# Attention heads in pairs, and latent scores as fp32r products of split parts

## The edit

Queries and keys: the compressed queries (`c_cqw`) are projected first instead of last, so their mean square is taken while the other jobs run. The up-projection of the latent queries is done in 128-column groups (two heads' 64-wide parts, four heads' 32-wide parts) instead of 96 columns for each head, and one rotation matmul replaces four. Keys are turned two tiles at a time into wider stores. No key tile is padded with zeros any more: keys of 64 features stand twice, in rows 0 to 63 and in rows 64 to 127, and the two heads of a pair use one half each. The latent keys and queries are each split into an fp32r part and the fp32r rest; the rope part is laid out in 96 rows (rounded, rest, rounded for the keys; rounded, rounded, rest for the queries), so that one product gives its three terms. A head's latent score is then four fp32r matmuls per 512 keys instead of two fp32 ones.

Index and sparse scores: the two heads of a pair are issued in turn, with 64 rows each. The sparse stage no longer uses the class shared with the latent one: it works on pairs, has two sets of buffers for the probabilities, takes the halo rows (16) first, and computes their values with 8 query columns in place of 2.

```diff
@@ -215,9 +215,9 @@
     k.c_vgc = add("vgc", kb=8, after=k.c_qkc)
     k.c_out = [add(f"out{h}", kb=(192, 8)[h]) for h in range(2)]
     k.c_kv = add("kv", kb=56)
+    k.c_cqw = add("cqw", after=k.c_out[1])
     k.c_aq = add("aq", after=k.c_out[1])
-    k.c_iq = add("iq", after=k.c_out[1])
-    k.c_cqw = add("cqw")
+    k.c_iq = add("iq")
     k.c_gate = [add(f"gate{h}") for h in range(4)]
     k.c_ba, k.c_bb = add("ba"), add("bb")
...
-    jobs = [(k.c_aq, b, aqT) for b in range(4)] + [(k.c_iq, b, iqT) for b in range(4)] + [(k.c_cqw, b, cqT) for b in range(2)]
+    jobs = [(k.c_cqw, b, cqT) for b in range(2)] + [(k.c_aq, b, aqT) for b in range(4)] + [(k.c_iq, b, iqT) for b in range(4)]
     NJ = len(jobs)
-    k.w.freed[k.c_aq], k.w.freed[k.c_iq], k.w.freed[k.c_cqw] = (mm, 4), (mm, 8), (iw_mm, 2)
+    k.w.freed[k.c_cqw], k.w.freed[k.c_aq], k.w.freed[k.c_iq] = (iw_mm, 2), (mm, 6), (mm, 10)
+    KEY_BANKS = ((4, 5, 0), (6, 7, 1))
+    ON_RANK_BANKS, PARTS_BANKS = (3, 2, 4, 5), (0, 1, 6, 7)
+    two = lambda b: banks[:, b, 0:2 * OWN].rearrange("p (b t) -> p b t", b=2)
     with nc.Block() as block:
         @block.sync
...
-            pool.wait_ge(zeroed, 7)
-            pool.memset(k.kr_pad[:, :], 0.0).then_inc(blank, 1)
-            pool.wait_ge(blank, 1)
-            for half in range(2):
-                other = slice(64 - 64 * half, 128 - 64 * half)
-                for g in range(2):
-                    pool.memset(k.ak_pad[other, 2 * g + half, :], 0.0).then_inc(blank, 1)
-                    pool.wait_ge(blank, 3 * half + g + 2)
-                pool.memset(k.ik_pad[other, half, :], 0.0).then_inc(blank, 1)
-                pool.wait_ge(blank, 3 * half + 4)
...
+            for c, (dst, src) in enumerate(((qn[:, 0:2, :], two(6)), (qn[:, 2:4, :], two(7)), (qr[:, :, :], two(0)))):
+                act.wait_ge(lat, c + 1)
+                nc.scalar.activation(dst, src, ACT.Copy).then_inc(lat_st, 1)
+            for n in range(NT // 2):
+                tok = slice(2 * n * P, (2 * n + 2) * P)
+                ak, ik, kr = KEY_BANKS[n % 2]
+                act.wait_ge(turned, 3 * n + 1)
+                nc.scalar.activation(k.ckv_hi[:, tok], banks[:, ik, 2 * P:4 * P], ACT.Copy).then_inc(by_act, 1)
+                act.wait_ge(turned, 3 * n + 2)
+                nc.scalar.activation(k.k_rope[:, tok], banks[0:96, kr, 0:2 * P], ACT.Copy).then_inc(by_act, 1)
+                act.wait_ge(turned, 3 * n + 3)
+                nc.scalar.activation(k.akT[:, :, tok].rearrange("p g (i t) -> p i g t", i=2), banks[:, ak, :].rearrange("p (i g t) -> p i g t", i=2, g=2),
+                                     ACT.Copy).then_inc(by_act, 1)
+            for c, b in enumerate(ON_RANK_BANKS):
+                first = 4 * (c // 2) + c % 2
+                act.wait_ge(qa_mm, 2 * (c // 2) + 2)
+                nc.scalar.activation(k.qa_hi[:, first:first + 3:2, :], two(b), ACT.Copy).then_inc(qa_st, 1)
+            for c, b in enumerate(PARTS_BANKS):
+                act.wait_ge(parts_mm, 2 * (c // 2) + 2)
+                nc.scalar.activation(k.q_rope[:, 2 * c:2 * c + 2, :], two(b)[0:96], ACT.Copy).then_inc(parts_st, 1)
...
+            def turn_keys(n):
+
+                ak, ik, kr = KEY_BANKS[n % 2]
+                tr = lambda out, src: nc.tensor.transpose(out, src, k.ident[:, :])
+                if n >= 2:
+                    pe.wait_ge(by_act, 3 * (n - 1))
+                    pe.wait_ge(by_dve, 3 * (n - 1))
+                for i in (2 * n, 2 * n + 1):
+                    tr(banks[:, ik, (i % 2) * P:(i % 2 + 1) * P], ik2[:, i, :])
+                    ins = tr(banks[:, ik, (2 + i % 2) * P:(3 + i % 2) * P], kv[:, i, C_CKV:C_CKV + P])
+                ins.then_inc(turned, 1)
+                for i in (2 * n, 2 * n + 1):
+                    ins = tr(banks[0:96, kr, (i % 2) * P:(i % 2 + 1) * P], kr3[:, i, :])
+                ins.then_inc(turned, 1)
+                for i in (2 * n, 2 * n + 1):
+                    for g in range(2):
+                        ins = tr(banks[:, ak, ((i % 2) * 2 + g) * P:((i % 2) * 2 + g + 1) * P], ak4[:, i, g * P:(g + 1) * P])
+                ins.then_inc(turned, 1)
+
+            job(0)
+            job(1)
             w = k.w.view(k.c_cqw)
             pe.wait_ge(spread, 1)
             for c, (rows, lhs) in enumerate(((P, lambda kb: k.nT[:, kb, HALO:OWN]), (16, lambda kb: nH[:, kb, :]))):
                 for kb in range(KB):
                     ins = nc.tensor.matmul(banks[0:rows, 4 + c, 0:8], lhs(kb), w[:, kb, 256:264], start=(kb == 0), stop=(kb == KB - 1))
                 ins.then_inc(iw_mm, 1)
+            job(2)
+            pe.wait_ge(zeroed, 6)
+            pe.wait_ge(cqn, 1)
+            for b in range(2):
+                ins = nc.tensor.matmul(banks[:, 6, 0:OWN], ones[:, :], cqs[:, b, :], start=(b == 0), stop=(b == 1))
+            ins.then_inc(sum_mm, 1)
+            for j in range(3, 9):
+                job(j)
+            pe.wait_ge(vec_in, 16 * 6)
+            rotate(0)
+            job(9)
+            pe.wait_ge(cqn, 3)
+            for g in range(4):
+                for b in range(2):
+                    ins = nc.tensor.matmul(banks[:, 6 + g // 2, (g % 2) * OWN:(g % 2 + 1) * OWN], wuq[:, b, P * g:P * g + P], cqT[:, b, :],
+                                           start=(b == 0), stop=(b == 1))
+                if g % 2:
+                    ins.then_inc(lat, 1)
+            pe.wait_ge(st, 9)
+            for r in range(2):
+                for b in range(2):
+                    ins = nc.tensor.matmul(banks[:, 0, r * OWN:(r + 1) * OWN], wuq[:, b, 512 + P * r:512 + P * r + P], cqT[:, b, :],
+                                           start=(b == 0), stop=(b == 1))
+            ins.then_inc(lat, 1)
             rotate(1)
-            pe.wait_ge(zeroed, 7)
-            pe.wait_ge(sums, 1)
-            for b in range(2):
-                ins = nc.tensor.matmul(banks[:, 4, 256:256 + OWN], ones[:, :], cqs[:, b, :], start=(b == 0), stop=(b == 1))
-            ins.then_inc(mm, 1)
-            def turn_keys(tiles):
-                for i in tiles:
-                    own_bank, other_bank = 2 + 2 * (i % 2), 3 + 2 * (i % 2)
-                    tr = lambda out, src: nc.tensor.transpose(out, src, k.ident[:, :])
-                    if i >= 2:
-                        pe.wait_ge(by_act, 2 * (i - 1))
-                        pe.wait_ge(by_dve, 4 * (i - 1))
-                    for g in range(2):
-                        ins = tr(banks[:, own_bank, g * P:(g + 1) * P], ak4[:, i, g * P:(g + 1) * P])
-                    ins.then_inc(turned, 1)
-                    tr(banks[:, other_bank, 0:P], ik2[:, i, :])
-                    tr(banks[:, other_bank, P:2 * P], kv[:, i, C_CKV:C_CKV + P])
-                    ins = tr(banks[0:96, other_bank, 2 * P:3 * P], kv[:, i, C_KR - 64:C_KR + 32])
-                    ins.then_inc(turned, 1)
-
-            pe.wait_ge(st, NJ)
+            pe.wait_ge(ready, 1)
+            pe.wait_ge(copies, 4)
+            pe.wait_ge(lat_st, 3)
+            pe.wait_ge(late, 1)
+            turn_keys(0)
+            turn_keys(1)
             pe.wait_ge(late, 2)
-            pe.wait_ge(ready, 1)
-            pe.wait_ge(copies, 6)
-            pe.wait_ge(sums, 3)
-            turn_keys(range(4))
-            for h in range(8):
-                if h >= 2:
-                    pe.wait_ge(lat_st, h - 1)
-                for b in range(2):
-                    ins = nc.tensor.matmul(banks[0:96, h % 2, 0:OWN], wuq[:, b, 96 * h:96 * h + 96], cqT[:, b, :], start=(b == 0), stop=(b == 1))
-                ins.then_inc(lat, 1)
-            turn_keys(range(4, NT))
-            pe.wait_ge(lat_st, 8)
-            pe.wait_ge(late, 2)
-            for c in range(4):
-                if c >= 2:
-                    pe.wait_ge(late, c + 1)
-                nc.tensor.matmul(banks[0:96, 6 + c % 2, 0:2 * OWN], rot[0:96, 1, 0:96], qf[0:96, 2 * c:2 * c + 2, :].rearrange("p b t -> p (b t)"),
-                                 start=True, stop=True).then_inc(rotd, 1)
-            for h in range(8):
-                if h >= 2:
-                    pe.wait_ge(qa_st, h - 1)
-                nc.tensor.matmul(banks[:, h % 2, 0:OWN], wukT[:, h, :], qf[0:64, h, :], start=True, stop=True).then_inc(qa_mm, 1)
+            nc.tensor.matmul(banks[:, 2, 0:2 * OWN], rot[:, 1, :], qr[:, :, :].rearrange("p b t -> p (b t)"), start=True, stop=True).then_inc(rotd, 1)
+            turn_keys(2)
+            turn_keys(3)
+            for g in range(4):
+                if g == 0:
+                    pe.wait_ge(late, 3)
+                if g == 2:
+                    pe.wait_ge(by_act, 9)
+                    pe.wait_ge(by_dve, 9)
+                for e in range(2):
+                    rows = slice(64 * e, 64 * e + 64)
+                    ins = nc.tensor.matmul(banks[:, ON_RANK_BANKS[2 * (g // 2) + e], (g % 2) * OWN:(g % 2 + 1) * OWN],
```

(196 more changed lines are left out.)

272 lines of the change are left out of this document (130 added, 142 removed).

## The computation

```python
a_q = apply_rope(a_q.reshape(b, s, A_HEADS, A_HEAD_DIM), cos_a, sin_a, A_ROT_DIM)
i_q = apply_rope(i_q.reshape(b, s, IDX_HEADS, IDX_DIM), ...) * (IDX_DIM ** -0.5)
i_k = apply_rope(rmsnorm(i_k, idx_k_norm_g[l])[:, :, None, :], ...)[:, :, 0, :]
# index scores, then the mask of the 256 best keys
dots = jnp.einsum('bqhd,bsd->bqhs', qib, ki)
iscore = jnp.einsum('bqh,bqhs->bqs', wib, jax.nn.relu(dots))
iscore = jnp.where(causal, iscore, -jnp.inf)
_, idx = lax.top_k(iscore, topk)
sc = jnp.einsum('bqgrd,bqkgd->bqgrk', qg, ksel) * scale
p = jax.nn.softmax(sc, axis=-1)
o = jnp.einsum('bqgrk,bqkgd->bqgrd', p, vsel)
# latent attention
c_q = rmsnorm(b_cq, q_a_norm_g[l])
q_b = jnp.einsum('bsr,rhd->bshd', c_q, w_uq[l])
c_kv = rmsnorm(b_ckv, kv_a_norm_g[l])
k_nope = jnp.einsum('bsr,rhd->bshd', c_kv, w_uk[l])
sc = (jnp.einsum('bqhd,bshd->bhqs', q_nope, k_nope)
      + jnp.einsum('bqhd,bsd->bhqs', q_rope, k_rope)) * scale
```

## Baseline

| what | before |
|---|---|
| timed, median of 3 | 1203.58 us |
| profiled execution, its own time | 1214.44 us |
| span of the slowest core (core 5) | 1212.7 us |
| spans of the 8 cores | 1179.9 to 1212.7 us |
| mean granted TensorE clock of the cores | 0.906 to 0.934 |
| PE busy, share of the span | 1079.8 us (89%) |
| DVE busy | 567.3 us (47%) |
| ACT busy | 432.7 us (36%) |
| one count of the bit search, DVE, 128x1024 | 1.28 us |
| one row of latent logits, DVE, 128x1024 | 1.23 us |
| one exponential, ACT, 128x1024 | 1.14 us |
| one store of turned probabilities, ACT, 128x512 | 0.60 us |

### Its profile

How to read it: one execution, slowest core, us unless ns; L and a number is a source line. 1 busy time by engine, 2 the same in 40 slices (tenths; PEclk the granted TensorE clock), 3 DMA queues, 4 the chain that set the end, 5 groups by cost and what they waited for, 6 DMA issues and landing times. The chain is left out here.

```text
span 1212.7 us, 16643 instructions; the slowest of 8 cores (1179.9 to 1212.7 us)
## 1 busy us (share of the span) xinstructions
PE 1079.8 (89%) x6584; PEld 878.5 (72%) x6584; DVE 567.3 (47%) x1136; ACT 432.7 (36%) x912; POOL 91.6 (8%) x164
## 2 busy tenths in 40 slices
PE   3689999997999998999799999779998599689997
PEld 2558789986899887965578888653576467689963
DVE  0613347453133836257737754464678842223311
ACT  2522443463422446246512322133566243023310
POOL 2000030000003000020032121100000000001100
PEclk8899989997998998999999999767788698789999
DMA  8800100011100003153031105600011110478861
GB/s 273 286 1 16 55 1 1 1 71 69 49 22 1 1 1 111 64 157 134 8 100 36 37 2 170 200 15 0 1 70 70 70 71 1 134 285 289 300 249 65
DMA packets 13844, 105.74 MB, mean 87 GB/s; under 512 B 4219, under 2 KB 4843, under 8 KB 8007
## 3 DMA queue, kind: packets, MB, share of 16 engines
q1 hardware_dynamic: 10022, 103.05, 25.1%
q10 hardware_dynamic: 3680, 1.61, 0.6%
q0 software_dynamic: 64, 0.02, 0.0%
HBM read 102.97 MB, written 0.64 MB: 85 GB/s over the span
## 5 line engine op out<-in xcount | busy, mean ns | idle before, releaser
L320 PE MATMUL banks<-chunk_hi,h_hi_at 128*128 128x256 f32 (+1 forms) x384 | 118.7, 309 | 3.6 <-DVE chunk_lo L427 2.6
L321 PE MATMUL banks<-chunk_lo,h_hi_at 128*128 128x256 f32 (+1 forms) x384 | 117.0, 305 | 0.0
L322 PE MATMUL banks<-chunk_hi,h_lo 128*128 128x256 f32 (+1 forms) x384 | 116.9, 304 | 0.0
L320 PE MATMUL banks<-h_hi_at,chunk_hi 128*128 128x512 f32 x224 | 91.4, 408 | 10.5 <-DVE chunk_lo L427 8.4
L322 PE MATMUL banks<-h_hi_at,chunk_lo 128*128 128x512 f32 x224 | 89.2, 398 | 0.0
L321 PE MATMUL banks<-h_lo,chunk_hi 128*128 128x512 f32 x224 | 89.2, 398 | 0.0
L2720 PE MATMUL banks<-ffn_inT,weights_at 128*128 128x130 f32 x704 | 81.6, 280 | 4.8 <-PEq L2590 4.8
L2720 PEld LDWEIGHTS banks<-ffn_inT,weights_at 128*128 128x128 f32 x704 | 81.5, 195 | 5.0 <-issue 5.0
L320 PEld LDWEIGHTS banks<-chunk_hi,h_hi_at 128*128 128x128 f32 x384 | 75.1, 196 | 8.4 <-DVE chunk_lo L427 3.0
L321 PEld LDWEIGHTS banks<-chunk_lo,h_hi_at 128*128 128x128 f32 x384 | 75.1, 195 | 2.5
L322 PEld LDWEIGHTS banks<-chunk_hi,h_lo 128*128 128x128 f32 x384 | 75.0, 195 | 2.5
(11 more groups left out here) (464 smaller groups left out, 2162.2 us busy)
## 6 DMA issues: line engine op xcount, KB each, us to landing
weights_at<-in_chunk_up SPq DMA_DIRECT2D x11, 2048.0 KB, 9.1
ada_weights<-in_chunk_ada SPq DMA_DIRECT2D x4, 2048.0 KB, 26.0
weights_at<-in_chunk_out SPq DMA_DIRECT2D x4, 2048.0 KB, 13.1
weights_at<-in_chunk_gate SPq DMA_DIRECT2D x4, 2048.0 KB, 8.1
weights_at<-in_chunk_down SPq DMA_DIRECT2D x4, 2048.0 KB, 8.4
x_tiles<-in_x SPq DMA_DIRECT2D x4, 1024.0 KB, 26.4
ada_gate_weights<-in_chunk_ada SPq DMA_DIRECT2D x2, 2048.0 KB, 15.8
x_ring<-in_x SPq DMA_DIRECT2D x8, 512.0 KB, 4.2
```

Source lines behind the costliest of these rows:

```text
L320: nc.tensor.matmul(out, a_hi, b_hi, start=start, stop=False)
L321: nc.tensor.matmul(out, a_hi, b_lo, start=False, stop=False)
L322: return nc.tensor.matmul(out, a_lo, b_hi, start=False, stop=stop)
```

## Timing with the edit

The edit saved 2.9% of the run time.

The changed kernel takes 1182.19 us (median of 5 executions, 1165.51 to 1194.81 us) against 1194.45 us before (5 executions, 1190.49 to 1205.39 us). The ratio of the two times is 0.9706, with a 95% interval of 0.9626 to 0.9786: about 35 us less, from 26 to 45. (It leaves out three of the five executions after, in which one die was slowed, and that is why the plain medians lie closer.)

The account below looks back on a forecast made before the run. The prediction took TensorE to bound the four changed stages. Its terms, 5 (keys and queries) + 8 (index) + 9 (latent) + 19 (sparse) = 41 us off, gave 1163 us, with a range of 1145 to 1182 us.

Parts of the forecast that it names:

- Keys and queries, forecast 5 us: Keys and queries stage: two waits go, three rotations fewer are set against eight new copy products; 5 us off.
- the two waits of 4.24 and 3.39 us: Keys and queries: TensorE's waits for a small load, now issued earlier, and for the squares of the compressed queries; both go.
- Index scores, forecast 8 us: Index stage: halved halo part and overlapping 64-row pairs cut TensorE from 18.7 to about 10 us; together 8 us off.
- The halved halo part: Index scores: the halo part of TensorE's work halves, saving 3.3 us.
- VectorE's additions: Index scores: eight VectorE additions of 1.28 us hold the stage, limiting the gain to 8 us.
- Latent scores, forecast 9 us: Latent attention: four fp32r matmuls take 1.6 us against 2.1 for two fp32; 1 us a head, 3 at the start.
- a floor of 8.5 us a head: Latent attention: VectorE's bit search comes close behind, at about 8.5 us a head against 9.5 before the change.
- a better start: Start of the latent stage, where VectorE waits for the first scores: 3 us more saved.
- Sparse attention, forecast 19 us: Sparse stage, TensorE full for 65 us: paired scores 5, halo scores 3.5, halo values about 7, paired values up to 7.
- The halo scores: Sparse stage: scores of the halo rows save 3.5 us.
- The overlap of values: Sparse stage: values of paired heads may save up to 7 us, with stores and exponentials next in line.
- The named way to a slow end: Pairs don't overlap outside the stick attention and new waits eat the rest: some 15 us saved, 1189 us.

## Review

### Why the prediction was right in direction and sum, and where its terms were not

**The outcome.** The prediction said 1163 us, 41 us off, within 1145 to 1182 us. The changed kernel takes 0.9706 (0.9626 to 0.9786) of the time before, about 35 us less; the median of all its executions, 1182.19 us, lies 0.2 us above the range. In the profiled executions the median span of the cores fell by 41.8 us: 14.4 us in keys and queries, 6.7 in the index scores, 8.4 in the latent attention, 12.0 in the sparse one. The main cause is that TensorE, which set the pace of these stages before, gets through its products in less time. 64-row products of two heads run side by side (5.4 us in the index stage at like clocks, 2.1 us in the sparse one), and so do the 64-column ones (5.3 us in the sparse stage). Four fp32r products cost about half of two fp32 ones (5.5 us in the latent stage on cores of full clock, some 10 on cores at 0.81). In keys and queries TensorE is busy for 36 us instead of 47, with as many instructions, at a median granted clock of 0.95 instead of 0.76. That the forecast sum came near is in part luck, since one term missed by 9.4 us and another by 7.0 us the other way.

**Keys and queries, forecast 5 us, measured 14.4.** The failed step is the one that took the two waits of 4.24 and 3.39 us as the gain, and set three rotations saved against eight copy products added as if they cancelled; the clock was put at nothing. With the new order of loads and products alone, in the kernel before, the stage took 58.1 us for 58.9: the waits came back for other things, such as up to 2.6 us for the weights of the index queries, which now come last. With the keys turned one tile at a time the changed kernel's stage took 48.1 us for 44.5 (up to 46.1 in runs that left this stage alone), so the wider stores are worth 2.0 to 3.6 us. The remaining 10 us go with the latent queries' new form and with the clock, and only the traces speak for them. The whole stage before (core 5), a part of it, and the whole stage after (core 3); the columns are window, length, busy us (instructions) of PE, PEld, DVE, ACT and POOL, granted clock, DMA share, GB/s:

```profile
752.09:817.54 65.45, 50.51 (x300) 44.07 (x301) 36.78 (x114) 16.52 (x50) 8.16 (x14) 0.69 0.36 113
787.50:799.50 12.00, 8.92 (x38) 7.88 (x39) 6.83 (x24) 4.04 (x12) 0.00 (x0) 0.50 0.14 60
755.52:801.50 45.98, 40.09 (x302) 37.77 (x303) 31.40 (x91) 15.06 (x39) 0.64 (x6) 0.81 0.54 186
```

Before, behind a wait of 3.39 us and across one of 2.60, the clock stood at 0.50, its lower level (1.2 GHz), for 12 us in which keys were turned and the latent queries projected. Over the cores the stage's clock was 0.69 to 0.84 before, 0.72 to 0.86 with the new order alone, and 0.81 to 1.00 after. Busy time times clock, a rough estimate of what the products would take at full clock, falls little: from 34.9 to 32.5 us by the two whole-stage rows above, and from 35.0 to 33.7 us by the median of the cores. Before: up-projection 5.74 us, four rotations 1.24 + 1.08 + 1.18 us with waits of 1.93 and 0.29 us between them, product with w_uk 4.73 us, together 16.2 us. After: 2.31 + 1.24, 0.82, 0.83 + 0.83, and the copies 1.32 us with waits of 0.23 and 0.53 us, together 8.1 us (core 3, clock 0.81), and the up-projection now fills what was a wait ahead of the first turned key. How much of the 10 us is the clock, and whether it stayed up because the waits went, no run separates.

**Index scores, forecast 8 us, measured 6.7.** The mechanism was right: matmuls of 64 rows, one head in rows 0 to 63 and the next in rows 64 to 127, run side by side, at 0.33 us an instruction for 0.58 on the slowest cores and 0.23 for 0.44 at full clock. At like clocks the stage took 23.7 to 24.0 us before, 18.6 after, and 24.0 to 24.2 with all scores taken over 128 rows again. So overlap is the gain of the stage. The halved halo part, on which the forecast put 3.3 us, does take less (1.88 us for 5.21, core 6 in both traces), but without overlap the stage ends no earlier than before, so waits that come with the pairs seem to cost about as much. The forecast had named VectorE's additions as what holds the stage, and rightly for full clock: VectorE is busy 11.4 us before and after, while TensorE goes from some 21 to 11.4, and the stage gains only 5.4. On the overlap, the Trainium skill states that small matmuls placed at different tiles of the array run concurrently ("TensorE: Matmul & The Clock Gate", Part 3), and these traces agree. The Trainium skill, "TensorEngine Tiling (Array Packing)", Theoretical Speedup, states up to 2x where a dimension is at most 64. These traces show 1.75x on the slowest cores and 1.9x at full clock.

**Latent scores, forecast 9 us, measured 8.4.** The size was near, but not for the reasons given. Four fp32r products start 0.26 us apart and take 1.05 us, not the 1.6 us that came from the mean duration of one (408 ns; in the stream each record lasts 0.43 us and the next starts within it); a head's scores, two blocks of keys, go from 4.2 to 2.1 us, twice the saving that was forecast. The bit search, given as a floor of 8.5 us a head, lets a head through in 7.4 to 7.7 us. With two fp32 products in place of the four fp32r ones the stage took 114.6 us for 103.5, so a better start alone is not the gain. But the forecast was right that VectorE comes close behind. After the change (core 5, 40 us of the stage, same columns) it is the busier of the two, and TensorE waits 11.2 us in the stage for the probabilities that VectorE writes:

```profile
845.00:885.00 40.00, 31.90 (x230) 29.12 (x229) 37.87 (x117) 29.79 (x58) 0.00 (x0) 0.94 0.27 99
```

A head takes 7.43 us on a core at 0.81 and 7.68 us on this one at full clock, so a faster TensorE no longer shortens it. Before, it took 9.5 and 7.9 us. The gain is therefore 5.5 us on full-clock cores and some 10 on cores at 0.81; 8.4 is the difference of medians, and the median before falls between the two groups.

**Sparse attention, forecast 19 us, measured 12.0.** The forecast listed up to 22.5 us of savings of TensorE, named stores and exponentials as next in line, and took 19. The failed step is the 3.5 us that it took off for waits, where the waits alone grew by 6.0. From the stage's first product to its last, before (core 5) and after (core 3), same columns:

```profile
966.55:1030.80 64.25, 62.53 (x440) 44.60 (x440) 19.13 (x36) 24.18 (x42) 0.00 (x0) 0.93 0.11 38
929.82:983.53 53.71, 45.99 (x368) 31.31 (x368) 19.85 (x44) 23.62 (x41) 0.00 (x0) 0.86 0.12 42
```

TensorE is busy 16.5 us less, but stands idle for 7.7 us instead of 1.7, and its clock is lower. (These two cores' stages differ by 10.5 us, the medians by 12.0.) Pairs make ScalarE's program hold two exponentials ahead of a store that TensorE waits for; with the store of each pair's first head moved ahead of them, the stage took 48.8 us, which is 16.7 less than before the change. The halo scores were forecast to save 3.5 us of 7.04; by their own rows they save 1.0, because they now open the stage, behind 6.33 us without a matmul, and run at a granted clock of 0.59 (8 instructions in 6.01 us, 0.75 us each) where they used to run at 1.00 in the middle of it (16 in 7.04 us, 0.44 each). That low clock is not new: before, the first two heads' own scores stood there, 8 instructions in 5.43 us at 0.70. All scores together went from 23.7 to 16.4 us, 7.3 us less for 8.5 forecast. The overlap of values was forecast at up to 7 us and is worth 5.3: issued one head behind the other, the same matmuls took 12.5 us for 7.7.

**The other side.** The named way to a slow end was that pairs would not overlap outside the stick attention, an earlier part of the kernel whose 64-row products already overlapped. They do, in the index scores and in the sparse scores and values.

### What to carry to other kernels

Take the cost of a product from how far apart starts lie in a full stream, not from its mean duration. A gain priced as "this wait goes away" needs a look at what the engine would wait for next; here the order that was to remove 7.6 us of named waits brought 0.8 us alone. Look at the granted clock behind a wait as well: the stage that gained most beyond its forecast has as many TensorE instructions as before, but a median granted clock of 0.95 in place of 0.76. When work is regrouped into pairs, read every other engine's program again: an operation for the next pair that stands ahead of a store for this one gives back part of what the pairing saved, here 4.7 us.

### What the runs showed of the hardware that wasn't expected

The order of issue did not matter for the 64-row scores. With four instructions of one head issued ahead of the other head's four, 32 took 10.2 us, as against 10.4 in turn; the 64-column values, 16 instructions a head, took 12.5 us one by one and 7.7 in turn. So four instructions of one half ahead of the other half's cost no overlap, and sixteen cost most of it; where between 4 and 16 that changes, and whether it is rows or columns that matters, no run here shows.

The granted clock of the latent stage differs between cores of one die. Before, cores 1 and 2 (same columns as above):

```profile
868.00:910.00 42.00, 40.68 (x249) 29.87 (x248) 37.73 (x117) 31.41 (x59) 0.00 (x0) 1.00 0.14 51
868.00:910.00 42.00, 42.00 (x221) 32.10 (x220) 32.23 (x97) 26.60 (x51) 0.00 (x0) 0.81 0.15 51
```

Four of the eight cores stood at 0.81 with TensorE busy all the time, and took 115.3 to 118.9 us for the stage; the other four took 108.5 us. After, two cores stand near 0.8 (105.9 and 107.8 us), the others at 0.87 to 0.96 (102.5 to 105.0 us). So the cheaper scores gained some 5.5 us on a core of full clock and some 10 us on a core at 0.81, and the metric is the slowest core. What makes one core of a die go to 0.81 and not its neighbour was not tried.
